# The RWKV state step written straight from PSUM as product times decay plus a pre-decayed old state

### Which function is being tuned?

```python
def _wkv_step(S, inp):
    r, w, k, v, kk, a = inp
    sa = jnp.einsum('bhvk,bhk->bhv', S, kk)
    S = (S * w[:, :, None, :] - sa[..., None] * (kk * a)[:, :, None, :]
         + v[..., None] * k[:, :, None, :])
    o = jnp.einsum('bhvk,bhk->bhv', S, r)
    return S, o
```

### What was edited?

After c = 1 and c = 3 the kernel before adds the product in PSUM to `Mst` into the SBUF tile `Mtmp` (one VectorE instruction), scales it to `M0` (two VectorE instructions, one for each head) and scales it to `Mst` (one ScalarE instruction). The changed kernel has ScalarE put `Mst` times the decay into `MstE` ahead of the product: for G = 0 in the ladder, behind the copies of stage 2, for G = 1 after the state of c = 1. VectorE then forms `M0` and, behind it, `Mst`, each as product times decay plus `MstE` with scalar_tensor_tensor. The waits for the state name VectorE's new signal "ns" instead of ScalarE's "ms".

```diff
 def scan(u):                                   # VectorE
             if x == 0:
-                prev = (g, "ms", 1) if G == 1 else (K.state_of[g], "ms", 3)
+                prev = (g, "ns", 0) if G == 1 else (K.state_of[g], "ns", 1)
                 if prev[0] is not None:
-                    E.wait_ge(S["act_sc"], prev)
+                    E.wait_ge(S["dve_sc"], prev)
                 for h in range(2):
                     ins = tt(M0[HS(h), HS(h)], src[HS(h), :], K.Mst[HS(h), j, :], ALU.add)
                 ins.then_inc(up((g, "m0", c)), 1)
             else:
-                tt(K.Mtmp[:, :], src, K.Mst[:, j, :], ALU.add).then_inc(up((g, "mt", G)), 1)
-                E.wait_ge(S["dve_sc"], (g, "mt", G))
-                if c == 3 and u.last:
-                    continue
-                for h in range(2):
-                    ins = ts(M0[HS(h), HS(h)], K.Mtmp[HS(h), :], K.EB[par][HS(h), G, 128:129], ALU.mult)
-                ins.then_inc(up((g, "m0", c)), 1)
+                E.wait_ge(S["act_sc"], (g, "me", G))
+                eb = K.EB[par][:, G, 128:129]
+                if not (c == 3 and u.last):
+                    for h in range(2):
+                        ins = stt(M0[HS(h), HS(h)], src[HS(h), :], eb[HS(h), :], K.MstE[HS(h), :], ALU.mult, ALU.add)
+                    ins.then_inc(up((g, "m0", c)), 1)
+                stt(K.Mst[:, j, :], src, eb, K.MstE[:, :], ALU.mult, ALU.add).then_inc(up((g, "ns", G)), 1)
...
 def scan(u):                                   # ScalarE
+            if k == 2 and not u.sample:
+                yield stage_at(2) + 1.0
+                if K.state_of[g] is not None:
+                    E.wait_ge(S["dve_sc"], (K.state_of[g], "ns", 1))
+                if K.me_before[g] is not None:
+                    E.wait_ge(S["dve_sc"], (K.me_before[g], "ns", 1))
+                act(K.MstE[:, :], K.Mst[:, j, :], AF.Copy, scale=K.EB[par][:, 0, 128:129]).then_inc(up((g, "me", 0)), 1)
...
-            for G in range(2):
-                yield chain_at(2 * G + 1) + 1.5
-                E.wait_ge(S["dve_sc"], (g, "mt", G))
-                act(K.Mst[:, j, :], K.Mtmp[:, :], AF.Copy, scale=K.EB[par][:, G, 128:129]).then_inc(up((g, "ms", 2 * G + 1)), 1)
+            yield chain_at(1) + 1.7
+            E.wait_ge(S["dve_sc"], (g, "ns", 0))
+            act(K.MstE[:, :], K.Mst[:, j, :], AF.Copy, scale=K.EB[par][:, 1, 128:129]).then_inc(up((g, "me", 1)), 1)
```

More of the change, by code:

```diff
@@ L1186, in final @@
         tr(ps[2][0:25, 0:128], K.pcarry[:, :], K.ident[:]).then_inc(S["pe_end"].up("pc"), 1)
-        E.wait_ge(S["act_sc"], (NU - 1, "ms", 3))
+        E.wait_ge(S["dve_sc"], (NU - 1, "ns", 1))
         for half in range(2):
@@ L1470, in prep @@
             if g >= 2 and not K.units[g - 2].sample:
-                E.wait_ge(S["act_sc"], (g - 2, "ms", 3))
                 E.wait_ge(S["dve_sc"], (g - 2, "end"))
@@ L1539, in scan @@
             if u.p > 0:
-                E.wait_ge(S["act_sc"], (K.same_head[u.p - 1, j], "ms", 3))
+                E.wait_ge(S["dve_sc"], (K.same_head[u.p - 1, j], "ns", 1))
             else:
@@ L2626, in emit @@
         K.Ufm = K.U[:, 1, :]
-        K.Mtmp = sb("Mtmp", (128, 64))
+        K.MstE = sb("MstE", (128, 64))
         K.Mst = sb("Mst", (128, 8, 64))
@@ L2634, in emit @@
         K.units = {u.g: u for u in UNITS}
-        K.before, K.same_head, K.state_of = {}, {}, {}
+        K.before, K.same_head, K.state_of, K.me_before = {}, {}, {}, {}
         prev = None
@@ L2638, in emit @@
             K.before[u.g] = prev
+            K.me_before[u.g] = prev
             if not u.sample:
```

### What does the profiler show before the change?

The page is one execution under the profiler, slowest core; times in us unless marked ns, Lnnn a source line. Parts: engine busy times, 40 slices in busy tenths (PEclk is TensorE's granted clock), DMA queues, the critical chain, the costliest instruction groups (busy, mean ns, idle before and its releaser), DMA issues.

```text
span 2369.6 us, 56432 instructions; the slowest of 8 cores (2347.0 to 2369.6 us)
## 1 busy us (share of the span) xinstructions
PE 1969.2 (83%) x21707; PEld 1112.9 (47%) x21707; DVE 1418.1 (60%) x3494; ACT 1224.8 (52%) x3111; POOL 840.1 (35%) x1634
## 2 busy tenths in 40 slices
PE   2788788788988896799888887888988897888886
PEld 1454444565444453444444453444444554445544
DVE  2555665555666664566677565656767665555555
ACT  2456455675554554555543545545545565545551
POOL 1333233443333432233443333243344242333331
PEclk9899799768999998899998998999998899889987
DMA  7359245995544537355454645544643445444453
GB/s 160 54 94 166 46 62 84 159 143 76 95 82 81 81 64 147 55 85 90 81 83 63 132 83 123 81 73 90 101 78 64 85 72 96 88 86 72 72 97 99
DMA packets 100014, 216.14 MB, mean 91 GB/s; under 512 B 43145, under 2 KB 45346, under 8 KB 99718
## 3 DMA queue, kind: packets, MB, share of 16 engines
q0 software_dynamic: 50320, 168.05, 44.0%
q1 hardware_dynamic: 49430, 44.49, 8.0%
HBM read 364.69 MB, written 15.86 MB: 161 GB/s over the span
## 4 chain that ended last, share of the span: by engine, by line
PE 55%; DVE 18%; ACT 13%; issue 8%; DMA 4%; POOL 2%; DVEq 0%; ACTq 0%; SPq 0%; POOLq 0%
PE ps L189 51%; PE ps L195 4%; ACT L198 3%; DVE s_dense L215 3%; ACT s_dense L198 2%; DVE s_M L208 2%; ACT s_XZY L201 1%; DVE s_xt L215 1%; PE ps L192 1%; DVE s_ot L215 1%; DVE s_rn L215 1%; DVE s_XZY L212 1%; ACT s_WT L201 1%; DVE s_R L212 1%; ACT s_xnb L198 1%
## 5 line engine op out<-in xcount | busy, mean ns | idle before, releaser
L189 PE MATMUL ps<-s_xnT,s_ring 128*128 128x512 bf16 (+1 forms) x4384 | 948.5, 355 | 12.8 <-DVE s_xnT L212 4.8
L189 PEld LDWEIGHTS ps<-s_xnT,s_ring 128*128 128x128 bf16 x4384 | 393.9, 103 | 238.6 <-issue 56.7
L201 ACT CAST s_XZY<-ps 128x256 bf16<-128x256 f32 (+2 forms) x816 | 256.8, 337 | 245.7 <-PE ps L189 242.4
L231 POOL DMA_DIRECT2D s_ring<-wall x288 | 167.0, 581 | 604.5 <-PE ps L189 583.1
L198 ACT ACT_TABLE_LOAD x147 | 188.6, 1283 | 153.9 <-PE ps L189 130.8
L212 DVE TENSOR_TENSOR s_XZY<-ps,s_XZY 128x128 bf16<-128x128 f32 (+1 forms) x672 | 175.5, 284 | 126.5 <-ACT s_XZY L201 100.7
L189 PE MATMUL ps<-s_XZY 64*64 64x64 bf16 (+1 forms) x4704 | 182.9, 209 | 63.5 <-DVE s_XZY L212 53.6
L189 PEld LDWEIGHTS ps<-s_XZY 64*64 64x64 bf16 x4704 | 128.8, 110 | 193.0 <-DVE s_XZY L212 149.8
L198 ACT ACTIVATE s_dense<-ps 128x512 f32<-128x512 f32 (+3 forms) x208 | 117.2, 566 | 145.8 <-PE ps L189 144.0
L215 DVE SCALAR_TENSOR_TENSOR s_dense<-s_dense,ps 128x512 f32<-128x512 f32 (+1 forms) x168 | 109.8, 653 | 126.7 <-ACT s_dense L198 77.8
L221 DVE CAST s_U<-ps 64x128 bf16<-64x128 f32 x272 | 77.0, 284 | 142.7 <-PE ps L192 137.0
(11 more groups left out here) (254 smaller groups left out, 4285.6 us busy)
## 6 DMA issues: line engine op xcount, KB each, us to landing
s_ring<-wall POOLq DMA_DIRECT2D x288, 512.0 KB, 6.4
s_xt<-xall SPq DMA_DIRECT2D x34, 512.0 KB, 10.5
y<-s_xt SPq DMA_DIRECT2D x17, 512.0 KB, 5.7
s_R<-ck POOLq DMA_DIRECT2D x16, 512.0 KB, 7.9
s_R<-cv POOLq DMA_DIRECT2D x8, 512.0 KB, 9.6
s_dense<-rdd SPq DMA_DIRECT2D x16, 256.0 KB, 5.3
s_dense<-cv POOLq DMA_DIRECT2D x8, 512.0 KB, 9.7
s_R<-swkv SPq DMA_DIRECT2D x16, 256.0 KB, 5.9
```

Source lines behind the costliest of these rows:

```text
L189: return self.put(self.e.matmul(out, lhsT, rhs, start=start, stop=stop))
L201: return self.put(self.e.copy(out=out, in_=in_))
L231: return self.e.dma_start(out=out, in_=in_)
```

### What were the times without the change?

| what | value |
|---|---|
| time, median of 3 runs | 2365.25 us (2364.2 to 2395.88) |
| the profiled execution: its own time | 2370.61 us |
| the profiled execution: span of its slowest core | 2369.6 us (all cores 2347.0 to 2369.6) |
| PE busy | 1969.2 us (83%) |
| DVE busy | 1418.1 us (60%) |
| ACT busy | 1224.8 us (52%) |
| POOL busy | 840.1 us (35%) |
| granted TensorE clock of that core | 0.909 |
| chain of waits that ended last | PE 55%, DVE 18%, ACT 13%, issue 8%, DMA 4%, POOL 2% |

### What happened to the run time?

Run time went down by 0.91%.

| what | before | after |
|---|---|---|
| time, median of 13 runs each | 2374.24 us | 2352.84 us |
| ratio of the times | | 0.9909, 95% interval 0.9888 to 0.993 |
| profiled execution: its own time / span of its slowest core | 2370.61 / 2369.6 us | 2352.16 / 2351.1 us |
| granted TensorE clock of that core | 0.909 | 0.908 |
| PE / DVE / ACT busy | 1969.2 / 1418.1 / 1224.8 us | 1967.2 / 1409.9 / 1222.8 us |

The kernel is 0.9% faster, about 21.6 us (0.0091 of 2374.24). The medians are of all 13 runs, the ratio of the fast ones alone, without the slow ones, in which four or all eight cores were granted a lower clock. The table's medians are over more runs than the 2365.25 us that stood ahead of the prediction.

A forecast was written before the change was run, and what follows sets the result against it. It took the kernel to be bound, where the change acts, by TensorE waiting for VectorE's M0. Of 11 us less waiting it took half, 6 us, off 2365.25 us, with nothing for ScalarE: 2359 us, range 2345 to 2373.

The forecast's parts named there:

- 16 us at most: Upper limit of the gain: 0.25 us saved at c = 1 in all 64 units.
- The two M0 writes start 0.25 us earlier: At c = 1, without the sum into Mtmp, VectorE starts writing M0 0.25 us earlier, so TensorE waits less.
- predicted 11 us less waiting after c = 1: TensorE's wait for the tile's scalings, seen 45 times among 64 units, shrinks by 0.25 us each: 11 us.
- predicted net of 6 us: Half of the 11 us, as some is lost where VectorE, not the wait, sets the pace.
- A scaling takes 0.51 us for two: Two M0 scalings on VectorE take 0.51 us; the new 64-column form was estimated at the same 0.25 us each.
- These keep their length: VectorE's three state-write instructions: 0.21 and 2 x 0.25 us before, three of about 0.25 after.
- Only c = 1 gains: No gain at c = 3: M0's next user comes many microseconds later, and the next ladder awaits all state writes.
- VectorE's total work is unchanged: VectorE's other instructions after c = 1, preparing the next unit, come no earlier, so some of the 11 us is lost.
- I count nothing: ScalarE's 92.9 us of waiting for Mtmp shrinks, but ScalarE is idle about half the time: no gain counted.
- The feared delay of the ladder: ScalarE's G = 0 scaling delays stage 3's copies: 64 x 0.35 = 22 us less the 11 saved, 2376 us.

### Why the prediction had the direction right and the size too small

The prediction was 6 us faster, 2359 us (from 2365.25), and 16 us at most; the kernel became 0.9% faster, about 21.6 us (median 2352.84 us, ratio 0.9909, 0.9888 to 0.993). The main cause is one that the prediction did not have. A unit of work is a chain of four steps, c = 0 to 3, and M0 is the bf16 state that TensorE waits for at each; after c = 1 and c = 3 it is written with the decay. The two VectorE scalings that wrote it, a pair, had every tensor in SBUF, and while GpSimd computed they were held up: 31 of 96 pairs, by 19.8 us together, one from 0.52 to 2.89 us. The new instructions take one tensor from PSUM, and none took over 0.294 us.

Three runs show it. With only those scalings rewritten in the kernel before, so that they also take in the product in PSUM and pass it over, it was 0.8% faster (ratio 0.9921, 0.9892 to 0.9951). With the same instruction, but a tensor in SBUF as the one that is passed over, 32 pairs were stretched and the ratio was 1.0037 (1.0001 to 1.0074). With the old scalings and three of GpSimd's products cut to 16 columns (which leaves the branch outputs incomplete), 0 pairs were stretched in the last pass instead of 6.

The Trainium skill has a rule for this on the page "SBUF — State Buffer", section "SBUF: two separate sides": VectorE and GpSimd share one pair of SBUF ports; whichever starts first has it for its whole instruction, and the other waits. On VectorE's side that concerns instructions in a two-port mode, and those with two SBUF inputs when the GpSimd instruction reads SBUF. The trace agrees: 31 stretched among the 38 pairs that would meet a computing GpSimd instruction, none among the 58 others, and both the form with one SBUF tensor and the one with two are affected, by 19.8 and 22.6 us. In which mode the one-tensor form ran no trace shows.

What stays open is the way from the hold-ups to the time. TensorE waited less for the state, but its granted clock was also higher: 0.916 on the mean of the eight profiled cores, 0.909 before. On the cores with complete records about 10 of 18 us were the same matmuls in less time, and 8 were waiting. The clock went with the form of the scalings: with that alone changed the mean of the eight cores was above 0.914 in nine of twelve runs, while the kernel before, run beside it, never had over 0.912 in 29; with SBUF scalings put back into the changed kernel it was 0.908 in the profiled execution. Why, no run shows.

That 2352.84 us lies inside the predicted 2345 to 2373 is in part luck: the gain itself, 16.6 to 26.6 us by its interval, is above the 16 us that the prediction allowed at most.

Step by step:

- "The two M0 writes start 0.25 us earlier": the mechanism was right. Measured at one step, TensorE starts 0.19 us earlier net, since the new instruction takes 0.28 and not 0.25 us. The predicted 11 us less waiting after c = 1 is there too: TensorE's weight loads waited 52.5 us for M0 with only the form of the scalings changed, and 42.0 us in the changed kernel. Its worth in time is not told from nothing: those two kernels have ratios of 0.9921 and 0.9909, and with M0 put 0.28 us later again the changed kernel had 0.994, with overlapping intervals. The predicted net of 6 us for this part fits but is not shown.
- "A scaling takes 0.51 us for two": this step failed. It took the length of one undisturbed pair for all. The mean of a single scaling was 355 ns against a median of 254 and a longest of 2619. The mean times the count is 68.1 us, the median times the count 48.8 us; the 19 us between them are the hold-ups, which the sum put at nothing.
- "These keep their length", said of the three state instructions: this failed as well. Undisturbed, the new three end 0.89 us after their start and the old three 0.76.
- "Only c = 1 gains": this failed too. 21 of the 31 stretched pairs, 12.0 of the 19.8 us, were at c = 3, where the next unit's opening transposes wait for the chain's end. With only the form of the scalings changed, TensorE's weight loads waited 8.8 us less there (36.1 to 27.3) and 7.3 us less at the chain's next step (59.8 to 52.5). In the changed kernel 4.0 us are left of the 8.8 (36.1 to 32.1), as the longer series of three ends later.
- "VectorE's total work is unchanged": nearly so, by cancellation. Summed over its instructions, durations went from 1543.0 to 1545.4 us: 19.8 us of hold-ups of M0 went, the new instructions are 13 us longer undisturbed (192 of 281 ns for 254, and 128 of 283 ns for 219), and about 9 us of hold-ups came back in other instructions without a PSUM tensor. Busy time, in which overlapping instructions count once, fell by 8.2 us (1418.1 to 1409.9).
- "I count nothing" for ScalarE, and no cost in the ladder: borne out. With ScalarE's part kept and the SBUF scalings put back, the ratio was 0.9996 (0.9969 to 1.0023). The feared delay of the ladder did not come.

### What carries over to other kernels?

Read mean and longest beside the median for each VectorE group on the critical loop; where the mean is far above the median and GpSimd computes at the long ones, suspect that the instruction is held up rather than slow, and test it by moving one of its tensors. If the data comes from PSUM anyway, let the instruction that feeds TensorE read it there: here the SBUF-only form was 10% shorter by itself (254 against 284 ns) and still cost 0.8% of the kernel. Part of the hold-up comes back in other SBUF-only instructions, here about 9 of 20 us, so what counts is which one TensorE waits for.

### What did the runs show of the hardware?

A scalar_tensor_tensor of 64 columns had a median of 284 ns with PSUM and SBUF tensors, 285 ns with two SBUF tensors; a tensor_scalar from SBUF 254 ns with a decay column as its scalar and 192 ns with a constant. Of these only the forms with all tensors in SBUF were stretched, to 2646 ns at most, and the decay column, which lies in SBUF, did not count as a tensor here: with it and one tensor from PSUM the longest was 294 ns. Of all VectorE instructions on the profiled core of the kernel before, none of the 2540 that read a PSUM tensor was more than 0.08 us above its group's median, and 140 of the 954 others were. A stretched pair could outlast two GpSimd products in a row (2.89 us beside 2.49), so it did not get in between them.
